# Modulation columns of the second half of K made by VectorE, and the fourth gate chunk run inside the opening

## The edit

The `ada_first` blocks of the second half of K (groups 16 to 31) are laid out transposed on the host: a block of 128 x 2048 has one output column of shift or scale per partition, and K along the row. The opening spreads silu(c) over all partitions (`spread_c`, sixteen matmuls against the identity, copied to `c_rows` by ScalarE in two halves). VectorE then makes one modulation column from one block with one product and sum (`add_column`). `group` and `pick_columns` are run for the first four eighths only. The high part and the full value of h in the second half are both made by ScalarE (`start_both`).

The sums' two banks are free after the fourth eighth, so the fourth chunk accumulates there: its eight tiles go between those of the second half (`START_ORDER`). Its sigmoid goes to a buffer of its own. The row groups that stood at tiles 24 to 31 are set at later tiles, and the convolution's rounds that stood beside the fourth chunk move to the first q tiles (two rounds at seven of eight tiles).

```diff
+        SUMMED = 4
+        START_ORDER = [(c, j) for j in range(SUMMED) for c in range(3)]
+        for j, late in zip(range(SUMMED, EIGHTHS), ((0, 1), (2, 3), (4, 5), (6,))):
+            START_ORDER += [*((3, o) for o in late), *((c, j) for c in range(3))]
+        START_ORDER.append((3, CT - 1))
+        START_TILES = len(START_ORDER)
...
-        PAIRS_AFTER = (24, 26, 28, 31, 33, 36, 39, 41, 43, 45, 47, 49, 64, 66, 68, 70)
+        PAIRS_AFTER = (33, 35, 36, 38, 39, 41, 42, 44, 45, 47, 48, 50, 64, 66, 68, 70)
...
+            def copy_c(half):
+                act.wait_ge(c_spread, 1)
+                act.activation(c_rows[:, half * TILE:(half + 1) * TILE],
+                               ps[:, 2 + 2 * half:4 + 2 * half, :].rearrange("p b n -> p (b n)"), ACT.Copy).then_inc(c_copied, 1)
+            def start_both(e):
+                act.wait_ge(cols_ready, e - SUMMED + 1)
+                act.wait_ge(hlo_ready, e - 1)
+                for k in range(2 * e, 2 * e + 2):
+                    s = act.activation(h_hi[:, k, :], xn_t[:, k, :], ACT.Identity,
+                                       scale=cols[:, 0, k:k + 1], bias=cols[:, 1, k:k + 1])
+                s.then_inc(hhi_ready, 1)
+                for k in range(2 * e, 2 * e + 2):
+                    s = act.activation(h_f0[:, k % 4, :], xn_t[:, k, :], ACT.Identity, ...).then_inc(hf_ready, 1)
...
+            def add_column(g):
+                sec, k, slot = g // 2 % 2, g // 4 * 2 + g % 2, slot_of(g)
+                dve.wait_ge(first_landed[slot], 16 * slot_uses(g))
+                w = slots[slot][:, :, :].rearrange("p a n -> p (a n)")
+                dve.tensor_tensor_reduce(w, w, c_rows[:, :], 1.0, bias_c[:, sec, k:k + 1], ALU.mult, ALU.add,
+                                         cols[:, 1 - sec, k:k + 1]).then_inc(mod_added, 1)
...
+            for e in range(SUMMED, EIGHTHS):
+                late = late_tiles(e)
+                add_column(4 * e)
+                lo(T_AG, late[0])
+                add_column(4 * e + 1)
+                for n in late[1:]:
+                    lo(T_AG, n)
+                add_column(4 * e + 2)
+                add_column(4 * e + 3)
+                scale_by_norm(e)
+                lo(T_AG, tile_of(0, e))
+                low_part(e)
+                lo(T_AG, tile_of(1, e))
+                lo(T_AG, tile_of(2, e))
+            lo(T_AG, START_TILES - 1)
...
+            def spread_c():
+                pe.wait_ge(xt_used, 6)
+                for k in range(KD):
+                    mm = pe.matmul(ps[:, 2 + k // 4, k % 4 * P:(k % 4 + 1) * P], cact[:, k:k + 1].to_broadcast([P, P]), ident[:, :],
+                                   start=True, stop=True)
+                mm.then_inc(c_spread, 1)
...
+            for n in range(3 * SUMMED - 3, START_TILES):
+                start_tile(n)
```

More of the change, by code:

```diff
@@ L92, in program @@
         h_hi, h_lo = h_both[:, 0, :, :], h_both[:, 1, :, :]
+        c_rows = at("c_rows", [P, D], 128 * KB)
         junk = at("junk", [P, D], 40 * KB)
@@ L212, in program @@
         slot_landed = [sem(f"slot_landed{i}") for i in range(5)]
+        mod_added = sem("mod_added")
+        cols_ready = sem("cols_ready")
+        c_spread = sem("c_spread")
+        c_copied = sem("c_copied")
         first_landed = [sem(f"first_landed{i}") for i in range(4)]
@@ L297, in program @@
         M, m = {}, 0
-        for name, n in (("start", 8), ("a_g1", 1), ("att1a", 4), ("a_sh2", 1),
+        for name, n in (("start", 5), ("a_g1", 1), ("att1a", 4), ("a_sh2", 1),
                         ("ln", 1), ("att1", 4), ("a_sc2", 1), ("x2", 5),
@@ L306, in program @@
         USE0 = {"a0": 0, "k1": 1, "gate1": 3, "qkv2": 3 + NCH, "gate2": 11 + NCH}
-        USE1 = {"g": 0, "v1": 2, "up1": 4, "kc2": 4 + NCH, "up2": 8 + NCH}
+        USE1 = {"g": 0, "v1": 1, "up1": 3, "kc2": 3 + NCH, "up2": 7 + NCH}
         USE2 = {"a1": 0, "q1": 1, "ff1": 3, "qkv2": 3 + NCH}
@@ L363, in conv_rounds, with first_rounds @@
             return 1 + step % 2
+        def first_rounds(step):
+            return 2 if step < CT - 1 else 1
         DVE_CONV = (6, 7)
@@ L383, in program, with late_tiles, tile_of, groups_summed @@
         EC = D // EIGHTHS
-        START_TILES = 3 * CT
+        SUMMED = 4
[4 more added lines that the diff above has]
+        START_TILES = len(START_ORDER)
+        FIRST_LATE = 3 * SUMMED
+        assert START_TILES == 4 * CT
         START_GROUPS = 4 * EIGHTHS
+        SUMMED_GROUPS = 4 * SUMMED
         GROUPS = START_GROUPS + 32
+        def late_tiles(e):
+            return [n for n in range(FIRST_LATE, START_TILES) if START_ORDER[n][0] == 3 and n < tile_of(0, e) and n > tile_of(2, e - 1)]
+        def tile_of(c, j):
+            return START_ORDER.index((c, j))
+        def groups_summed(g):
+            return g + 1 if g < SUMMED_GROUPS else g + 1 - (START_GROUPS - SUMMED_GROUPS)
         def sums_bank(e):
@@ L458, in mixer_tile @@
                 if n < START_TILES:
-                    tile_in(n, ag_chunk(*((0, 0), (0, 1), (1, 0))[n % 3]), n // 3)
-                elif n < T_QKV1:
-                    tile_in(n, ag_chunk(1, 1), n - START_TILES)
+                    chunk, j = START_ORDER[n]
+                    tile_in(n, ag_chunk(*((0, 0), (0, 1), (1, 0), (1, 1))[chunk]), j)
                 elif n < T_OUT1:
@@ L471, in first_group @@
             def first_group(g):
-                if g >= 4:
+                if g >= SUMMED_GROUPS + 4:
+                    sp.wait_ge(mod_added, g - 3 - SUMMED_GROUPS)
+                elif g >= 4:
                     sp.wait_ge(group_done, g - 3)
@@ L486, in _ @@
                 mixer_tile(n)
-            for e in range(2, EIGHTHS):
+            for e in range(2, SUMMED):
                 first_group(4 * e)
@@ L494, in _ @@
                 mixer_tile(3 * e + 2)
+            for e in range(SUMMED, EIGHTHS):
+                late = late_tiles(e)
+                first_group(4 * e)
+                mixer_tile(late[0])
+                first_group(4 * e + 1)
+                for n in late[1:]:
+                    mixer_tile(n)
+                first_group(4 * e + 2)
+                first_group(4 * e + 3)
+                for c in range(3):
+                    mixer_tile(tile_of(c, e))
+            mixer_tile(START_TILES - 1)
             for n in range(START_TILES, T_FF1):
@@ L676, in group @@
                 elif g < START_GROUPS + 3:
-                    pool.wait_ge(group_done, START_GROUPS - 4 + slot + 1)
+                    pool.wait_ge(mod_added, START_GROUPS - SUMMED_GROUPS - 4 + slot + 1)
                 else:
-                    pool.wait_ge(group_done, g - 2)
+                    pool.wait_ge(group_done, groups_summed(g - 3))
                 pool.dma_start(slots[slot][:, :, :], src).then_inc(slot_landed[slot], 16)
@@ L744, in _ @@
                 if k < 6:
-                    pool.wait_ge(group_done, GROUPS - 5 + k)
+                    pool.wait_ge(group_done, groups_summed(GROUPS - 6 + k))
                 else:
@@ L933, in start_hi @@
                 s.then_inc(hhi_ready, 1)
-            for e in range(EIGHTHS):
+            def copy_c(half):
[10 more added lines that the diff above has]
+                for k in range(2 * e, 2 * e + 2):
+                    s = act.activation(h_f0[:, k % 4, :], xn_t[:, k, :], ACT.Identity,
+                                       scale=cols[:, 0, k:k + 1], bias=cols[:, 1, k:k + 1]).then_inc(hf_ready, 1)
+            for e in range(SUMMED):
                 if e >= 2:
@@ L946, in _ @@
                 hi(T_AG, 3 * e + 1)
+                if e == 0:
+                    copy_c(0)
+                    copy_c(1)
                 hi(T_AG, 3 * e + 2)
+            act.wait_ge(xt_used, 8)
+            for e in range(SUMMED, EIGHTHS):
+                for n in late_tiles(e):
+                    hi(T_AG, n)
+                hi(T_AG, tile_of(0, e))
+                start_both(e)
+                hi(T_AG, tile_of(1, e))
+                hi(T_AG, tile_of(2, e))
+            hi(T_AG, START_TILES - 1)
             def mixer_hi(n):
@@ L952, in mixer_hi @@
                     if n == tile_before(last) + RING + 1:
-                        act.wait_ge(group_done, last + 1)
+                        act.wait_ge(group_done, groups_summed(last))
                         act.activation(dst[:, :], ps[:, 6 + b, :], ACT.Copy).then_inc(tr_free[b], 1)
@@ L958, in _, with sigmoid_of_g @@
                 mixer_hi(n)
-            def sigmoid_of_g(tiles):
+            def sigmoid_of_g(i, tiles):
                 chunk_wait(T_AG, tiles)
-                for t in range(NT):
-                    s = act.activation(nat_a[:, t, :], ps[:, 2 + t, :], ACT.Sigmoid)
-                s.then_inc(pair_free[1], 1)
+                if i == 0:
+                    for t in range(NT):
+                        s = act.activation(nat_a[:, t, :], ps[:, 2 + t, :], ACT.Sigmoid)
+                    s.then_inc(pair_free[1], 1)
+                else:
```

(79 more changed lines are left out.)

## The computation

```python
def first_block(x, c, ada_w, ada_b, mix_pre_g, ...):
    c_act = jax.nn.silu(c)
    mod = c_act @ ada_w[l] + ada_b[l]              # 2048 -> 6 * 2048
    sh1, sc1, g1, sh2, sc2, g2 = jnp.split(mod, N_MOD, axis=-1)
    h = rms_norm(x, mix_pre_g[l]) * (1.0 + sc1[:, None, :]) + sh1[:, None, :]
    y = hybrid_mixer(h, w_in[l], ...)
    x = x + g1[:, None, :] * rms_norm(y, mix_post_g[l])
    ...

def hybrid_mixer(h, w_in, conv_w, conv_b, conv_ln_g, conv_ln_b, w_out):
    q, k, v, a, g = jnp.split(h @ w_in, ...)       # each 1024 wide
    u = a * jax.nn.sigmoid(g)
    u = causal_depthwise_conv(u, conv_w, conv_b)   # 31 taps
    ...
```

## The kernel as it stood

| what | before |
|---|---|
| time, median of 3 | 2548.64 us |
| profiled execution | 2546.96 us, span 2545.3 us |
| TensorE busy | 2500.2 us, 98% |
| VectorE busy | 1844.7 us, 72% |
| ScalarE busy | 1297.2 us, 51% |
| moved by DMA | 623.93 MB, mean 245 GB/s |
| granted TensorE clock, 0 to 50 us | 0.93 of full speed |
| the same, 50 to 412 us | 1.00 |

### Its profile

The page is one execution under the profiler, slowest core; times in us unless marked ns, Lnnn a source line. Parts: engine busy times, 40 slices in busy tenths (PEclk is TensorE's granted clock), DMA queues, the critical chain, the costliest instruction groups (busy, mean ns, idle before and its releaser), DMA issues.

```text
span 2545.3 us, 37790 instructions
## 1 busy us (share of the span) xinstructions
PE 2500.2 (98%) x13202; PEld 2067.2 (81%) x13202; DVE 1844.7 (72%) x2315; ACT 1297.2 (51%) x1843; POOL 158.2 (6%) x283
## 2 busy tenths in 40 slices
PE   7999999999999999999999999999999999999999
PEld 5877887787888888887878787887888888888887
DVE  4359898778988879887765666557688866676565
ACT  3368765544444445566433333335665655565454
POOL 0012000322200000000000000000000000000000
PEclk9999999999999999999999999999999999999999
DMA  9999787699987878886555555555588866656554
GB/s 398 416 334 371 265 308 267 222 338 328 333 286 244 284 254 300 284 314 208 197 165 171 167 171 171 170 166 177 159 286 284 264 197 189 189 169 204 194 192 166
DMA packets 220496, 623.93 MB, mean 245 GB/s; under 512 B 21060, under 2 KB 26468, under 8 KB 209120
## 3 DMA queue, kind: packets, MB, share of 16 engines
q1 hardware_dynamic: 205664, 554.76, 64.3%
q0 software_dynamic: 13904, 64.87, 7.1%
q10 hardware_dynamic: 816, 2.83, 0.3%
HBM read 616.57 MB, written 5.80 MB: 245 GB/s over the span
## 4 chain that ended last, share of the span: by engine, by line
PE 77%; DMA 10%; DVE 7%; ACT 3%; issue 2%; SPq 0%; POOL 0%; DVEq 0%; ACTq 0%
PE ps L2534 13%; PE ps L2474 10%; PE ps L2476 10%; PE ps L2475 10%; PE ps L2536 6%; PE ps L2951 6%; PE ps L2953 5%; PE ps L2952 5%; DMA raw<-in_w_down 3%; DVE w_lo L1554 2%; PE ps L2509 2%; PE ps L2513 2%; PE ps L2511 2%; DMA ada<-in_ada_w 2%; DMA raw<-in_w_in_tiles 1%
## 5 line engine op out<-in xcount | busy, mean ns | idle before, releaser
L1554 DVE TENSOR_TENSOR w_lo<-raw,w_hi 128x1024 fp32r<-128x1024 f32 x758 | 922.4, 1224 | 488.3 <-ACT w_hi L842 486.7
L842 ACT ACTIVATE w_hi<-raw 128x1024 fp32r<-128x1024 f32 x758 | 800.0, 1058 | 877.6 <-PE ps L2476 356.4
L2534 PE MATMUL ps<-h_both,w_hi 128*128 128x512 f32 (+1 forms) x1392 | 485.3, 395 | 1.8 <-DVE h_both L1658 0.8
L2474 PE MATMUL ps<-w_hi,h_both 128*128 128x512 f32 x1152 | 460.6, 400 | 6.7 <-DVE h_both L1658 4.3
L2476 PE MATMUL ps<-w_hi,h_both 128*128 128x512 f32 x1152 | 449.0, 390 | 0.0
L2475 PE MATMUL ps<-w_lo,h_both 128*128 128x512 f32 x1152 | 448.5, 389 | 0.0
L2536 PE MATMUL ps<-h_both,w_lo 128*128 128x256 f32 (+1 forms) x1392 | 386.6, 278 | 0.0
L2534 PEld LDWEIGHTS ps<-h_both,w_hi 128*128 128x128 f32 x1392 | 261.3, 188 | 65.0 <-DVE h_both L1658 1.4
L1574 DVE SCALAR_TENSOR_TENSOR acc<-ada,cact,acc 128x1024 f32<-128x1024 f32 x224 | 288.5, 1288 | 7.8 <-DMA ada<-in_ada_w 3.7
L2951 PE MATMUL ps<-w_hi,f_hi 128*128 128x512 f32 x680 | 265.3, 390 | 1.0 <-DVE z_up L2350 0.5
L2474 PEld LDWEIGHTS ps<-w_hi,h_both 128*128 128x128 f32 x1152 | 216.4, 188 | 61.5 <-issue 9.6
(11 more groups left out here) (306 smaller groups left out, 3090.6 us busy)
## 6 DMA issues: line engine op xcount, KB each, us to landing
ada<-in_w_ada SPq DMA_DIRECT2D x192, 512.0 KB, 4.3
raw<-in_ffn_w_up SPq DMA_DIRECT2D x160, 512.0 KB, 4.5
raw<-in_na_w_qkv SPq DMA_DIRECT2D x96, 512.0 KB, 4.8
raw<-in_w_gate SPq DMA_DIRECT2D x88, 512.0 KB, 5.2
raw<-in_w_up SPq DMA_DIRECT2D x88, 512.0 KB, 4.9
raw<-in_w_down SPq DMA_DIRECT2D x87, 512.0 KB, 5.4
raw<-in_ffn_w_down SPq DMA_DIRECT2D x86, 512.0 KB, 4.5
raw<-in_w_in_tiles SPq DMA_DIRECT2D x80, 512.0 KB, 8.3
```

Source lines behind the costliest of these rows:

```text
L842: act.activation(w_hi[:, s, :], raw[:, s, :], ACT.Copy).then_inc(hi_ready, 1)
L1554: dve.tensor_tensor(w_lo[:, s, :], raw[:, s, :], w_hi[:, s, :].bitcast(F32), ALU.subtract).then_inc(lo_ready, 1)
L2474: pe.matmul(o, hi_[:, k, a], wh, start=(k == 0), stop=False)
L2534: pe.matmul(ps[:, 4 * part + g, :].rearrange("p (a n) -> p a n", a=2)[:, :, n], w_hi[:, s, a], h_both[:, :, k, n], start=(k == 0 and ts[-1 ...
```

## A guess before measuring

The prediction took TensorE to bound the kernel, without gaps in the opening. 18 us gained, less 5 for VectorE's products, less 2 for the moved row groups, left 11 us: 2537.5 us expected, range 2528 to 2547.

## Measured

The kernel needs nearly the same time, 0.18% more.

The changed kernel takes 2553.89 us (median of 18 runs, 2546.83 to 2558.36), beside 2549.34 us for the kernel before in its 18 runs. The ratio is 1.0018, with a 95% interval of 1.0011 to 1.0025: slower by some 4.5 us, where 11 us less had been forecast. The profiled execution took 2550.67 us, its span 2548.7 us.

The account below looks back on a forecast made before the run.

Parts of the forecast that it names:

- The second term: Behind the opening: eight moved row groups, 8.4 MB, were to take back 2 us of the 18 us gained.
- TensorE bounds the opening, and some 18 us are to be gained, all on the path.: Opening: sixteen groups leave TensorE, 14.7 us, with four picks and most of 2.8 us idle; some 18 us gained.
- VectorE's products cost some 5 us of the lead.: Opening, second half of K: an eighth takes VectorE about 18 us against TensorE's 16; some 5 us over three or four eighths.
- The 2.8 us of idle time from 135 to 172 us: Fourth gate chunk's old place: TensorE's idle time there, 2.8 us, was mostly to go as well.
- The eight row groups cost about 2 us net.: Behind the opening: 22 us of transfers with 7.4 us of TensorE work; a few us of waits, partly covered by earlier start.
- The sixteen matmuls that spread silu(c): Start of the opening: estimated at 4 us, standing where TensorE waited for the first columns.
- The prediction's way to the other side: Opening eighths take 23 us in VectorE's order, row groups then wait at every pair; end near 2557 us; slower 0.11.

## Afterwards

### Why the prediction was wrong

**The main cause.** The change takes work from TensorE but no byte from the DMA engines. It moves eight blocks of 1 MB (the first row groups, weights of later modulation sections) from beside the fourth gate chunk into the q, k and v tiles behind the opening, where the DMA engines were already 0.95 to 0.98 busy, and there TensorE waits for blocks: 9.2 us in the first 300 us, 4.1 before. The change was 11.9 us ahead at the end of the q tiles, and 1.2 us behind at the end of the k tiles; that stretch grew by 13.1 us, from 32.6 to 45.7 us, of which one pair of row groups more is 1.8. With 21 of the 24 blocks of the stretch cut to 2 KB, and everything else as changed, it took 35.3 us and the kernel 2537.85 us instead of 2553.89 (0.9952 of the kernel before instead of 1.0018). The kernel before was not run with that cut. With the moved groups cut down in both kernels, the change was 5.2 us faster than the kernel before (2541.40 beside 2546.55 us).

**The forecast's sum beside the traces.** It was 18 us gained in the opening, less 5 for VectorE's products, less 2 for the eight row groups: 11. At equal work, with the pairs counted that one kernel had behind it and the other not, the opening won 11.9 - 3.7 = 8.2 us by the end of the q tiles, where 13 were forecast, and the next stretch took 13.1 - 1.8 = 11.3 us, where 2 were forecast. The second term is the larger miss.

**"TensorE bounds the opening, and some 18 us are to be gained, all on the path."** This is the step that failed first. It was read from TensorE's 84.96 busy of 85 us between 50 and 135 us. The same line says that the DMA engines were 1.01 busy at 412 GB/s. An eighth of K brings four blocks of 1 MB and three tiles of 0.5 MB, 5.77 MB, which at 412 GB/s take 14.0 us, and an eighth took 13.74 us: two limits lay on top of each other. The chain that ended last in the kernel before, from 98 to 132 us, already goes through weight tiles (start us, us, what):

```profile
101.16 12.38 DMA raw<-in_w_in_tiles
...
115.90 15.69 DMA raw<-in_w_in_tiles
```

The first four eighths, which have the same blocks and tiles in both kernels, show it too. In the changed kernel TensorE began the second eighth's groups at 29.56 us instead of 32.05, after a higher granted clock (1.00 instead of 0.60 from 24 to 30 us). It then stood longer at the opening's blocks (before and after, until 300 us: total us, times, longest), and at the picks of the fourth eighth nothing of the lead was left, 66.02 beside 65.89 us:

```profile
PE ps L2704 <- DMA slot<-in_ada_first: 0.6, 2, 0.4
PE ps L2820 <- DMA slot<-in_ada_first: 4.4, 6, 1.4
```

In the changed kernel an eighth of the second half brings five tiles, 6.82 MB, 16.7 us at its 408 GB/s, and took 17.0 us (from 86.70 to 103.71 us in the chain), while TensorE was busy for 14.65 us of it. From 50 to 135 us TensorE idled 8.6 us, where it had idled 0.04. Of the 14.7 us of groups that it was spared, and of some picks, about 8 us were won by the end of the q tiles: the lead there was 11.9 us, but two pairs of row groups, 3.7 us, were still to come that the kernel before had behind it. The 2.8 us of idle time from 135 to 172 us did not go either: TensorE idled 4.3 us there, after a wait of 4.1 us for h of the last eighth and one of 2.7 us for the convolution's input to be written, and the granted clock of the stretch fell from 1.00 to 0.91. The Trainium skill, "DMA: Bandwidth & Descriptors", section Specifications, gives 435 GB/s as the ceiling of the path into SBUF; the trace agrees as far as it goes, with 418 GB/s as the highest rate of a stretch of 20 us here, at a DMA share of 1.02.

**"VectorE's products cost some 5 us of the lead."** The pace per eighth was nearly foreseen, 17.0 us measured where 18 were expected, but by luck and not for its reason. The sum as it was worded, four products of 2.29 us, five low parts of 1.22 and four ScalarE instructions of 0.59 less one low part, gives 16.4 us, and VectorE was busy for 15.7. The five tiles took TensorE 14.65 us and not 16, so its four waits for h came to 9.6 us, where 5 were forecast. With the product over half the elements (1.28 us instead of 2.35) the fourth chunk was done only about 1 us earlier, and the kernel took 1.0010 of the kernel before instead of 1.0018, intervals that overlap. VectorE was the second limit, right behind the transfers.

**"The eight row groups cost about 2 us net."** The prediction did set 22 us of transfers for 8.4 MB against 7.4 us of TensorE's work, and then wrote down a few us of waits, covered by an earlier start. The start was later, not earlier: the first block was asked for at 126.15 us instead of 114.27. GpSimd's timeline of the changed kernel shows when the blocks were asked for:

```profile
126.15 0.57 POOL L722 DMA_DIRECT2D slot<-in_ada_w  x1 [120.51 <-DVE cols L1820]
129.26 0.55 POOL L722 DMA_DIRECT2D slot<-in_ada_w  x1 [2.53 <-DVE cols L1820]
...
136.83 0.54 POOL L722 DMA_DIRECT2D slot<-in_ada_w  x1 [5.95 <-DVE h_both L1834]
162.09 0.54 POOL L722 DMA_DIRECT2D slot<-in_ada_w  x1 [24.73 <-PE ps L2854]
```

There are three slots. Their blocks were asked for by 137 us, and none came free until the first pair ran behind the fourth chunk, at 162 us; in the kernel before the next block was asked for at 140 us. In those 25 us the DMA engines had little but those blocks and the weight tiles to bring: from 135 to 172 us their share was 0.72, at 265 GB/s, where it had been 0.91 at 335. So 2.6 MB less was brought in these 37 us, and had to be brought later, at the 391 and 360 GB/s of 172 to 252 us, with TensorE waiting. From 50 to 252 us the two kernels moved about the same, 76.5 MB before and 75.0 MB after by the rates of their stretches (before: 412, 335, 347 and 380 GB/s).

**What was right.** The sixteen matmuls that spread silu(c), estimated at 4 us, ran for 3.82 us from 22.21 us on, where TensorE had stood for 4.18 us before its first tile. That tile's matmuls start at 26.54 us, beside 26.66, and the clock granted in the first 50 us rose from 0.93 to 1.00. VectorE's product over a block took 2.35 us, 2.29 us expected. The prediction's way to the other side, a time near 2557 us, named the row groups' waits, which is what happened, though at five of twelve pairs and not at every one, and with eighths of 17 us and not 23.

**What stays open.** That the three slots keep the DMA engines slack from 135 to 172 us is read from the times of the requests, and no run gave them a fourth. That a fourth slot, filled in that time, would turn the change into a gain follows from this reading, but wasn't tried. No run took bytes out of the opening itself, so that the transfers set its pace rests on the rates, the waits and the run with the halved product.

### What to carry to other kernels

Read the DMA share and rate in the same line as TensorE's busy time, and work out bytes over rate for each stage: where that quotient equals the stage's length, taking work from an engine gains little in it. When work with its own loads is moved to a later stage, count its bytes there and ask what the DMA engines can do in the time that it left; if the buffers that would be filled ahead are few, that time may be lost. A lead at one mark of the trace is worth nothing until the next stage has kept it, so compare two or three marks and not the stage alone.

### What the runs showed of the hardware

A wait of 3.4 us on one block of the k tiles was followed by matmuls that took 0.21 us each instead of 0.12, and a granted clock of 0.50 from 222 to 226 us, the lower level of 1.2 GHz: so this wait cost more than itself. The same followed the waits of 4.1 and 2.7 us at the end of the opening, which end at 136.59 and 152.44 us. The stretches of 4 us behind them, which hold both levels:

```profile
136.00:140.00 4.00, 3.41 (x16) 3.42 (x17) 3.75 (x4) 2.65 (x3) 0.54 (x1) 0.57 0.87 297
153.00:157.00 4.00, 4.00 (x23) 4.00 (x22) 2.19 (x3) 3.35 (x8) 0.00 (x0) 0.57 0.50 164
```

With 21 blocks cut, the clock stayed at 1.00 from 157 to 237 us. The product with a sum scaled almost with its length, 2.35 us for 2048 elements and 1.28 us for 1024.
